# First FFN of a decoder trunk: gate and up of three features at a time in 15 products from 15 forms of x, h through DRAM, down projections in groups of four features

**Trace summary.** How to read it: one execution, slowest core, us unless ns; L and a number is a source line. 1 busy time by engine, 2 the same in 40 slices (tenths; PEclk the granted TensorE clock), 3 DMA queues, 4 the chain that set the end, 5 groups by cost and what they waited for, 6 DMA issues and landing times.

```text
span 1776.1 us, 31745 instructions
## 1 busy us (share of the span) xinstructions
PE 1761.7 (99%) x11953; PEld 1749.1 (98%) x11953; DVE 1318.1 (74%) x2434; ACT 649.6 (37%) x1277; POOL 641.4 (36%) x669
## 2 busy tenths in 40 slices
PE   8999999999999999999999999999999999999998
PEld 7999999999999999999999999999999999999998
DVE  7658978778877876813775769977887797788766
ACT  7411333333433333533112545333333333333324
POOL 2787232332333232203995221233233332323321
PEclk9999999999999999999999999999999999999999
DMA  6142111112111111365113501111111111111112
GB/s 174 36 131 94 44 54 49 54 48 60 42 54 54 48 54 51 135 130 125 48 42 115 170 13 54 48 54 48 54 48 54 54 45 57 48 54 48 54 49 96
DMA packets 162647, 119.75 MB, mean 67 GB/s; under 512 B 10258, under 2 KB 156242, under 8 KB 161988
## 3 DMA queue, kind: packets, MB, share of 16 engines
q1 hardware_dynamic: 157012, 110.10, 21.1%
q0 software_dynamic: 864, 5.28, 0.9%
q10 hardware_dynamic: 4624, 2.36, 0.6%
HBM read 102.01 MB, written 15.72 MB: 66 GB/s over the span
## 4 chain that ended last, share of the span: by engine, by line
PE 97%; DVE 2%; ACT 0%; issue 0%; DVEq 0%; POOL 0%; POOLq 0%
PE bank_pair L1136 26%; PE bank_pair L1138 25%; PE bank_pair L1137 25%; PE bank_down L1136 6%; PE bank_down L1138 6%; PE bank_down L1137 6%; DVE XL L2334 1%; DVE HT L2311 1%; PE bank_pair L1552 0%; PE bank_pair L1525 0%; PE bank_pair L1648 0%; PE bank_pair L1544 0%; PE bank_pair L1246 0%; DVE S L2328 0%; DVE T L2328 0%; PE bank_down L1288 0%
## 5 line engine op out<-in xcount | busy, mean ns | idle before, releaser
L1136 PE MATMUL bank_pair<-XHM,U_hi 128*128 128x344 f32 x720 | 230.4, 320 | 0.2 <-DVE XLM L2356 0.2
L1137 PE MATMUL bank_pair<-XLM,U_hi 128*128 128x344 f32 x720 | 229.7, 319 | 0.0
L1138 PE MATMUL bank_pair<-XHM,U_lo 128*128 128x344 f32 x720 | 229.7, 319 | 0.0
L2574 DVE SCALAR_TENSOR_TENSOR HT<-bank_pair,HT 128x344 f32<-128x344 f32 x378 | 186.3, 509 | 50.7 <-PE bank_pair L1138 50.5
L3231 POOL TENSOR_TENSOR U_lo<-AST,U_hi 128x512 fp32r<-128x512 f32 x74 | 106.2, 1437 | 268.5 <-ACT U_hi L1712 268.5
L1136 PE MATMUL bank_pair<-XH,U_hi 128*128 128x344 f32 x608 | 194.1, 319 | 0.0
L1138 PE MATMUL bank_pair<-XH,U_lo 128*128 128x344 f32 x608 | 194.1, 319 | 0.0
L1137 PE MATMUL bank_pair<-XL,U_hi 128*128 128x344 f32 x608 | 194.0, 319 | 0.0
L1136 PE MATMUL bank_pair<-XH,WH 128*128 128x344 f32 x576 | 186.6, 324 | 4.2 <-DVE XL L2334 4.2
L1137 PE MATMUL bank_pair<-XL,WH 128*128 128x344 f32 x576 | 184.2, 320 | 0.0
L1138 PE MATMUL bank_pair<-XH,WL 128*128 128x344 f32 x576 | 184.2, 320 | 0.0
(11 more groups left out here) (401 smaller groups left out, 4918.8 us busy)
## 6 DMA issues: line engine op xcount, KB each, us to landing
DQ_raw<-in_ffn_w_down SPq DMA_DIRECT2D x52, 256.0 KB, 2.8
U_raw<-in_ffn_w_gate SPq DMA_DIRECT2D x40, 256.0 KB, 3.0
AST<-in_ffn_w_gate SPq DMA_DIRECT2D x40, 256.0 KB, 2.9
U_raw<-in_ffn_w_up SPq DMA_DIRECT2D x40, 256.0 KB, 3.3
AST<-in_ffn_w_up SPq DMA_DIRECT2D x40, 256.0 KB, 2.9
RAW<-in_w_in SPq DMA_DIRECT2D x16, 512.0 KB, 4.5
DQR<-in_ffn_w_down SPq DMA_DIRECT2D x25, 256.0 KB, 2.9
X<-in_x_prompt SPq DMA_DIRECT2D x8, 512.0 KB, 8.6
```

The source lines that it names most:

```text
L1136: pe.matmul(out, wh, xh, start=first, stop=False, skip_group_check=onto)
L1137: pe.matmul(out, wh, xl, start=False, stop=False, skip_group_check=onto)
L1138: return pe.matmul(out, wl, xh, start=False, stop=last, skip_group_check=onto)
L2574: dve.scalar_tensor_tensor(ht, STEP_BANKS[STEP_BANK[n]][:, 0:TW], 0.5, ht, ALU.mult, ALU.add).then_inc(pair_free, 1)
```

**Timings so far.**

| what | us |
| --- | --- |
| median of three runs (lowest, highest) | 1778.43 (1777.66, 1778.76) |
| span of the profiled execution | 1776.1 |
| TensorE busy | 1761.7 (99%) |
| VectorE busy | 1318.1 (74%) |
| ScalarE busy | 649.6 (37%) |
| GpSimd busy | 641.4 (36%) |

**Reference program.**

```python
def swiglu(x, w_gate, w_up, w_down):
    return (jax.nn.silu(x @ w_gate) * (x @ w_up)) @ w_down

def decoder_layer(x, ...):
    h = x + 0.5 * swiglu(rmsnorm(x, ffn1_norm), ffn1_w_gate, ffn1_w_up, ffn1_w_down)
    ...   # projection w_in, S5 and convolution mixers, w_out
    h = h + 0.5 * swiglu(rmsnorm(h, ffn2_norm), ffn2_w_gate, ffn2_w_up, ffn2_w_down)
```

**Change tried.** The plain features become seven. The other 15 are taken in five triples: for each, a pass of gate and a pass of up multiply a 3 x 2 block of weights by a 2 x 3 block of x in 15 products (18 would be plain), from 15 forms of x, made once, and of the weights, 11 sums of which GpSimd makes in every pass. A bank of PSUM carries a running chain of products; ScalarE copies and VectorE adds snapshots of it into nine accumulators. All of h is stored to DRAM, as is the residual, whose place the forms of x take. Then the down projections of 20 features run as five groups of four, in quarters of the same nine steps, with twice the depth to a step; the last two features are a plain pair as before.

```diff
-FO = 4
+FO = 7
+TRIPLES = (NF - FO) // 3
+GROUPS = (NF - 2) // 4
...
+PASS_ORDER = ("R1", "R2", "R9", "R4", "R6", "R3", "R7", "R0", "R5", "R8", "R13", "R14", "R11", "R12")
+TAIL = "R10"
...
+UNIT_SUMS = ("R1", "R9", "R4", "R12", "R6", "R3", "R8", "R13", "R14", "half", "R11")
...
+            def run_step(i):
+                t, name = RUN[i]
+                pe.wait_ge(un_ready, i + 1)
...
+                for c in range(4):
+                    m = slice(c * P, (c + 1) * P)
+                    last = product3(out, hi[:, m], lo[:, m], xhi[:, c], xlo[:, c], name in OPENS and c == 0, c == 3,
+                                    name not in OPENS)
+                last.then_inc(run_done, 1)
...
+            for i in range(len(RUN)):
+                run_step(i)
+            for n in range(GROUP_STEPS):
+                group_step(n)
...
+                    run_past("R12")
+                    load_ht(2, 5, DC)
+                    sp.wait_ge(un_ready, len(RUN))
+                    load_group_h(0, B23)
+                    run_past(TAIL)
+                    load_group_w(1)
...
             # VectorE
+            for n in range(GROUP_STEPS):
+                k, name = GROUP_RUN[n]
+                g, q = divmod(k, 4)
+                group_add(n)
+                if name == "M1" and k == 0:
+                    sums_low(1)
+                if name == "M3" and k + 2 < 4 * GROUPS:
+                    sums_low(k + 2)
+                if g + 1 < GROUPS:
+                    if q == 0 and name == "M7":
+                        group_mix(g + 1, T1)
+                        group_mix(g + 1, T2)
+                    if q == 0 and name == "P2":
+                        group_mix(g + 1, T4)
+                        group_mix(g + 1, T3)
+                    if q > 0 and name in ("M2", "P1", "P2"):
+                        group_low(g + 1, GROUP_FORMS[3 * (q - 1) + ("M2", "P1", "P2").index(name)])
...
             # GpSimd
+            for t_pass in range(2 * TRIPLES):
+                for name in UNIT_SUMS:
+                    run_sum(t_pass, name)
+            for k in range(4):
+                mix_sums(k)
+                quarter_low(k)
...
-            ffn_passes(0)
+            for k in range(4, 4 * GROUPS):
+                mix_sums(k)
+                quarter_low(k)
```

More of the change, by code:

```diff
@@ L265, in step_base @@
 def step_base(p):
[L267 removed]
+    return GROUP_STEPS + sum(steps_of(i) for i in range(p))
 def quarter_end(n):
@@ new lines, in _counts @@
+def _counts():
+    act, dve, first, final, ended = 0, 0, {}, {}, {}
+    for i, (t, name) in enumerate(RUN):
+        for m, j, _ in FIRST_SNAPS.get(name, ()):
+            act += 1
+            first[t, m, j] = act
+        if name == DIRECT and t % 2 == 0:
+            act += 1
+            first[t, 0, 1] = act
+        ended[i] = [act, 0]
+        if i > 0:
+            before, last = RUN[i - 1]
+            if before % 2 == 0:
+                for m, j in FINALS.get(last, ()):
+                    act += 1
+                    final[before, m, j] = act
+    for i, (t, name) in enumerate(RUN):
+        for m, j, _ in ADD_SNAPS.get(name, ()):
+            dve += 1
+            first[t, m, j, name] = dve
+        if name == DIRECT and t % 2 == 1:
+            dve += 1
+            final[t, 0, 1] = dve
+        ended[i][1] = dve
+        if t % 2 == 1:
+            for m, j in FINALS.get(name, ()):
+                dve += 1
+                final[t, m, j] = dve
+    return first, final, ended
@@ new lines, with on_bank, act_reads, dve_reads @@
+SNAPPED, GATED, ENDED = _counts()
+def on_bank(i):
+    t, name = RUN[i]
+    same = [n for n in range(max(0, i - 40), i) if (RUN[n][0] % 2, CHAIN[RUN[n][1]]) == (t % 2, CHAIN[name])]
+    return same[-1] if same else None
+def act_reads(i):
+    t, name = RUN[i]
+    return name in FIRST_SNAPS or (name == DIRECT and t % 2 == 0)
+def dve_reads(i):
+    t, name = RUN[i]
+    return name in ADD_SNAPS or (name == DIRECT and t % 2 == 1)
+def raw_number(t, block):
+    return len(RAW_LOADS) * t + RAW_LOADS.index(block)
@@ new lines, in sum_number, with step_number @@
+def sum_number(t, name):
+    return len(UNIT_SUMS) * t + UNIT_SUMS.index(name) + 1
+def step_number(name):
+    return X_STEPS.index(name) + 1
+GROUP_FORMS = (B11, T1, B21, T2, B22, B13, B23, T3, T4)
+GROUP_MIXED = (T1, T2, T4, T3)
+GROUP_PLACE = {B11: 0, B21: 1, B22: 2, T1: 3, T2: 4, T4: 5, T3: 6, B13: 7, B23: 8}
+GROUP_RUN = []
+for _k in range(4 * GROUPS + 1):
+    for _name in ("M1", "M5", "M4", "M2", "M6", "M3", "P1", "M7", "P2"):
+        _at = _k - (_name == "M4")
+        if 0 <= _at < 4 * GROUPS:
+            GROUP_RUN.append((_at, _name))
@@ new lines, with group_bank, group_last, quarter_last @@
+GROUP_AT = {step: i for i, step in enumerate(GROUP_RUN)}
+GROUP_STEPS = len(GROUP_RUN)
+def group_bank(k, name):
+    return {"M2": 4, "P1": 5, "P2": 4, "M5": 2 + k % 2, "M3": 2 + k % 2}.get(name, k % 2)
+def group_last(g):
+    return GROUP_AT[4 * g + 3, "M4"] + 1
+def quarter_last(k):
+    return GROUP_AT[k, "M4"] + 1
+def quarter_buffer(k):
+    return 0 if k == 0 else 1 + (k - 1) % 3
+def buffer_uses(k):
+    return sum(quarter_buffer(n) == quarter_buffer(k) for n in range(k + 1))
+def last_uses(buffer):
+    return sum(quarter_buffer(n) == buffer for n in range(4 * GROUPS))
@@ L918, in load_c @@
                         sp.dma_start(CL[:, ri, :, twice * NS:(twice + 1) * NS], rows).then_inc(c_in, 16)
[L920 to L932, removed]
+            for f in range(FO):
+                if f + 1 < FO:
+                    load_first(0, f + 1)
+                    load_first(1, f + 1)
+                if f == 0:
+                    load_c()
+                if f == 1:
+                    for h in range(2):
+                        sp.wait_ge(xt_free[h], S8 + 1)
+                    sp.dma_start(HTD, HT[:, :, :]).then_inc(ht_out[0], 16)
+                if f < FO - 1:
+                    for tb in range(TB):
+                        sp.wait_ge(banks_free[1], UNITS["up1"].at(f).full(tb))
+                        sp.dma_start(HD[f, :, cols(tb)], T[:, cols(tb)]).then_inc(fo_out[0], 16)
             wide = [[a[f"ffn{e}_w_{name}"][0].rearrange("(c p) m -> p c m", p=P) for name in ("gate", "up")] for e in (1, 2)]
@@ new lines, in store_h @@
+            def store_h(t, m, j):
+                sp.wait_ge(dve_taken, GATED[t, m, j])
+                sp.dma_start(h_dram(t, m, j), h_block(m, j)).then_inc(hb_out[store_group(m, j)][0], 16)
+            sp.wait_ge(ca_out, 16)
+            sp.wait_ge(bs_out, 32)
+            for at in range(5):
+                load_raw(0, at)
+            for tb in range(TB):
+                sp.wait_ge(banks_free[1], UNITS["up1"].at(FO - 1).full(tb))
+                sp.dma_start(HD[FO - 1, :, cols(tb)], T[:, cols(tb)]).then_inc(fo_out[0], 16)
@@ new lines, in load_ht, with run_past @@
+            def load_ht(n, first, last):
+                sp.dma_start(HT[:, first:last, :], HTD[:, first:last, :]).then_inc(ht_in[n][0], 16)
+            LAST = 2 * TRIPLES - 1
+            def run_past(name):
+                sp.wait_ge(run_done, AT[LAST, name] + 1)
+            for t in range(2 * TRIPLES):
+                up = t % 2 == 1
+                if t < LAST:
+                    load_raw(t + 1, 1)
+                if t == LAST:
+                    run_past("R1")
+                    load_ht(0, 0, 2)
+                    run_past("R4")
+                    load_ht(1, 2, 5)
+                if up:
+                    store_h(t, 1, 0)
+                    store_h(t, 0, 0)
+                if t == LAST:
+                    run_past("R3")
+                    load_group_h(0, B11)
+                    load_group_h(0, B21)
+                    load_group_h(0, B22)
+                    run_past("R0")
+                    load_group_h(0, None)
+                    load_group_w(0)
+                if up:
+                    store_h(t, 0, 1)
+                    store_h(t, 1, 1)
+                if t < LAST:
+                    for at in range(2, 5):
+                        load_raw(t + 1, at)
+                if up:
+                    store_h(t, 0, 2)
+                if t + 1 < LAST:
+                    load_raw(t + 2, 0)
+                if t == LAST:
+                    run_past("R11")
+                    load_group_h(0, B13)
+                if up:
+                    store_h(t, 2, 1)
+                if t < LAST:
+                    load_raw(t + 1, 5)
+                if up:
+                    store_h(t, 1, 2)
+                    store_h(t, 2, 2)
+                if t == LAST:
+                    run_past("R12")
[4 more added lines that the diff above has]
+                    load_group_w(1)
+                if up:
+                    store_h(t, 2, 0)
@@ new lines, in _ @@
+            for m, j in ((0, 0), (2, 1), (2, 0)):
+                wait_stored(sp, m, j, TRIPLES)
+            load_group_w(2)
+            load_group_w(3)
```

(260 more changed lines are left out.)

849 lines of the change are left out of this document (556 added, 293 removed).

**Effect.** Run time went up by 7.5%.

The changed kernel takes 1911.6 us (median of four runs, 1909.4 to 1914.0) against 1778.3 us: a ratio of 1.0749 with a 95% interval of [1.0733, 1.0764], 133 us slower.

The account below looks back on a forecast made before the run. The prediction took TensorE to set the time: 28 us of matmuls removed, less 16 us of added waits (6, 6 and 4), so 12 us faster. It gave 1766 us, range 1750 to 1792; faster 0.56, same 0.09, slower 0.35.

Parts of the forecast that it names:

- The work that goes: Gate, up and down projections: 64 fewer block products, 192 matmuls at 157 ns as upper bound, removing about 28 us.
- The run of 150 products: Gate and up passes: VectorE has about 20 to 22 us per 26 us pass; 6 us given for waits at pass ends.
- The down groups: Per quarter TensorE about 9.6 us, VectorE nearly 9; with GpSimd loaded more, some quarters bound by VectorE: 6 us.
- The start of the groups: It waits for h, the reloaded residual and a second weight buffer freed only at the run's end: 4 us.
- The way to the other side: Groups: GpSimd stretches VectorE's splits by half or more, quarters about 1.3 us longer; with the transition about 1790 us; slower 0.35.

**Why the prediction was wrong.**

The main cause of the 133 us: in the down groups the in-order programs of ScalarE and VectorE put the emptying of PSUM banks behind a weight load issued in the same quarter. With only the order of a few operations changed on these two engines the kernel took 1833.1 us instead of 1911.6, 78.5 us less, and a group of four quarters 44.2 us instead of 65.

- **The work that goes.** The forecast counted 192 matmuls less at up to 157 ns, about 28 us. The profile after has exactly 192 fewer, and in undisturbed stretches they still come 157 ns apart. This was right; its own numbers give 30 us. The forecast's 26 us for a pass and 9.6 us for a quarter are likewise under what 157 ns gives: 28.3 us for the 180 matmuls of a pass and 10.4 us for the 66 of a quarter.
- **The run of 150 products.** 6 us of waits at the ends of passes were allowed; about 9 us are lost from 270 to 500 us. Right in kind, a little small.
- **The start of the run.** The forecast had no term for it, and about 29 us are lost there. GpSimd makes tables of the state space part before the run. Before, they ended at 147 us, and GpSimd's first weight sum came at 181 us with TensorE full throughout. Now they end at 183 us: the last table starts 25 us later and takes 51 us instead of 40, by the same operations, beside VectorE's work on the forms of x. The run's first loads wait until that table is stored (190.4 us), and GpSimd's first sums stand behind it in its program; TensorE stood still for 13.7 us until 197.3 us. With most of one table left out, 16 us more of TensorE's work fitted into the 60 us of that stretch, and the time fell by 8.6 us.
- **The down groups.** The forecast set about 9 us of VectorE's work per quarter against 9.6 us of matmuls and allowed 6 us for quarters bound by VectorE. This is the step that failed: it compared sums of busy time, as if each engine could do its work in any order. The sum itself was nearly right, for VectorE was busy 8.7 us a quarter; but a quarter took 16.3 us. What set it was a loop through the engines' program orders: load 3.4 us, sums on GpSimd 2.9, high parts on ScalarE 1.7, low part on VectorE 1.4, then the addition that frees a bank, and the next load only after TensorE has worked on for 7.65 us. In the groups' steady state alone 69 us were lost.
- **The start of the groups.** 4 us were allowed for loads that come late; about 52 us are lost from 500 to 600 us, half of them before 540 us, where the groups start. With the orders changed, GpSimd's powers moved and its table cut, 25 us were still lost in the transition. Preparing the first group later made the long stop shorter and left the time as it was (1804.9 us against 1806.1). What bounds the transition stays open.
- **The way to the other side.** The forecast's case for a slower kernel was GpSimd stretching VectorE's splits, about 1790 us. The direction came true, not the cause: with the order changed, VectorE did the same work with GpSimd busier beside it, 9.4 us a quarter, and a quarter came to 11.0 us.

No kernel that ran gained: even with the orders changed, the start eased by leaving work out and the powers moved, it took 1806.1 us, still 1.5% over before.

**What to carry to other kernels.**

Where engines run fixed in-order programs, adding up busy time only bounds a stage from below. Follow one buffer instead: from the event that frees it, through load, sums, splits and what stands behind them in each program, to the event that frees the next one; if a mandatory step (here emptying PSUM) stands behind an operation on data just requested, the stage runs at the length of that round trip. Causes in series hide one another, so that a repair that is worth little alone may be worth more after the larger one.

**What the runs showed of the hardware.**

GpSimd's products of 128 x 256 elements for the table took 731 ns on average before and 954 ns after, where VectorE made the forms of x beside them. The same rows of GpSimd, first of before and then of after, with count, shortest, median and longest time in ns, first and last start in us:

```profile
L3092 POOL TENSOR_TENSOR PROD<-CA,AP x32: 617/622/1487, 107.4 to 145.5; 128x256 f32<-128x256 f32 x32
```

```profile
L3757 POOL TENSOR_TENSOR PROD<-CA,AP x32: 616/623/2002, 132.1 to 181.5; 128x256 f32<-128x256 f32 x32
```

The shortest time is the same, but the longest is 2.4 times the shortest before and over three times after, so that the work is stretched only in places. Two rows of the kernel after show such a place, VectorE's instruction with two inputs in SBUF and GpSimd's two products beside it:

```profile
176.58 2.13 DVE L2942 TENSOR_TENSOR XF_lo<-XF_raw,XF_hi 128x1376 fp32r<-128x1376 f32 x1
177.34 2.54 POOL L3757 TENSOR_TENSOR PROD<-CA,AP 128x256 f32<-128x256 f32 x2
```

The two products at 172.9 us, with VectorE idle (167.8 to 176.2 us), took 1.32 us; so did the two at 112.1 us before, beside VectorE's additions from a PSUM bank into `HT`, with one input in SBUF. The Trainium skill (GPSIMD Engine Reference, section 8, Key points) says that GpSimd shares its SBUF interfaces with VectorE and contends with VectorE's instructions that have two SBUF inputs; the rows agree with it, with up to 2.0 us for an operation of 0.62 us, though no run here took VectorE's work away to show it.
